# Moving the prompt's window-attention scores and softmax ahead of the first sample pair's score sums

## The edit

In DVE's program the scaling of the FoX output, the copy of the turned convolution rows, the norm of the samples' convolution rows and the copy of the turned SWA queries and keys now stand ahead of the samples' own-row terms, and `row_max(1)` stands ahead of `sample_add(0)`. PE turns the SWA queries and keys and multiplies the scores before it turns the first pair's maximum. ACT does `softmax(1)` before `sample_exp(0)`. `probs_out(1)` on DVE stands ahead of `sample_add(2)`. `sample_values(0)` still stands ahead of `turn_p(1)` on PE, and SP's program is the same. Nothing is computed differently.

```diff
@@ -751,8 +751,8 @@
                     act.activation(small[0:64, 0:1], small[0:64, 0:1], ACT.Exp, scale=-0.5).then_inc(S("mix_r"), 1)
                     act.wait_ge(S("qk_turned"), V("qk_turned", 1))
                     act.activation(qkT[:, :, 0:P], ps[:, 4, :].rearrange("p (t n) -> p t n", t=4), ACT.Copy).then_inc(S("qk_act"), 1)
+                    softmax(1)
                     sample_exp(0)
-                    softmax(1)
                     probs_out(1)
 
                     act.wait_ge(S("mix_ss"), V("mix_ss", 2))
@@ -1208,6 +1208,19 @@
                         stt(oms[:, j, :], ps[0:OROWS, 7, 0:GW], den, C("head_block", OROWS), ALU.mult, ALU.mult).then_inc(S("oms"), 1)
 
 
+                    attend_scale(0, 256)
+                    dve.wait_ge(S("ck_turned"), V("ck_turned", 2))
+                    dve.tensor_copy(ck[:, 1, 0:512], ps[:, 6, :])
+                    dve.tensor_copy(ck[:, 1, 512:896], ps[:, 7, 0:384]).then_inc(S("ck_dve"), 1)
+                    dve.wait_ge(S("s_silu"), V("s_silu", 1))
+                    dve.memset(small[64:96, 0:1], 1.0)
+                    ch(tt2(cv[0:64, 7, :], cv[0:64, 8, :], cv[0:64, 8, :], ALU.mult))
+                    red(small[0:64, 0:1], cv[0:64, 7, :], AX.X, ALU.add).then_inc(S("mix_ss"), 1)
+                    dve.wait_ge(S("qk_turned"), V("qk_turned", 1))
+                    dve.tensor_copy(qkT[:, :, P:L], ps[:, 5, :].rearrange("p (t n) -> p t n", t=4)).then_inc(S("qk_dve"), 1)
+                    dve.wait_ge(S("mix_r"), V("mix_r", 1))
+                    ts(cv[:, 8, :], cv[:, 8, :], small[0:96, 0:1], C("q_scale", 96), ALU.mult, ALU.mult).then_inc(S("s_conv"), 1)
+
                     own = v_own[:, 0, 0:GW]
                     for k, (qc, kc) in enumerate(((QB_, KB_), (QA, KA))):
                         ch(tt2(own, smp[:, qc:qc + GW], smp[:, kc:kc + GW], ALU.mult))
@@ -1219,27 +1232,13 @@
                     dve.memset(v_own[:, :, GW:GW + 1], 1.0)
                     ch(dve.tensor_copy(v_own[:, 0, 0:GW], smp[:, VB_:VB_ + GW]))
                     dve.tensor_copy(v_own[:, 1, 0:GW], smp[:, VA:VA + GW]).then_inc(S("v_own"), 1)
+                    row_max(1)
                     sample_add(0)
-                    attend_scale(0, 256)
                     sample_add(1)
-                    dve.wait_ge(S("ck_turned"), V("ck_turned", 2))
-                    dve.tensor_copy(ck[:, 1, 0:512], ps[:, 6, :])
-                    dve.tensor_copy(ck[:, 1, 512:896], ps[:, 7, 0:384]).then_inc(S("ck_dve"), 1)
                     dve.wait_ge(S("lf_sb"), V("lf_sb", 3))
                     sample_bias(0)
-
-                    dve.wait_ge(S("s_silu"), V("s_silu", 1))
-                    dve.memset(small[64:96, 0:1], 1.0)
-                    ch(tt2(cv[0:64, 7, :], cv[0:64, 8, :], cv[0:64, 8, :], ALU.mult))
-                    red(small[0:64, 0:1], cv[0:64, 7, :], AX.X, ALU.add).then_inc(S("mix_ss"), 1)
                     sample_top(0)
                     sample_shift(0)
-                    dve.wait_ge(S("mix_r"), V("mix_r", 1))
-                    ts(cv[:, 8, :], cv[:, 8, :], small[0:96, 0:1], C("q_scale", 96), ALU.mult, ALU.mult).then_inc(S("s_conv"), 1)
-
-                    dve.wait_ge(S("qk_turned"), V("qk_turned", 1))
-                    dve.tensor_copy(qkT[:, :, P:L], ps[:, 5, :].rearrange("p (t n) -> p t n", t=4)).then_inc(S("qk_dve"), 1)
-                    row_max(1)
 
                     dve.wait_ge(S("ck_act"), V("ck_act", 2))
                     dve.wait_ge(S("ck_dve"), V("ck_dve", 1))
@@ -1260,8 +1259,8 @@
                     ch(tt2(kb2[0:B, 0:GW], smp[:, VD:VD + GW], smp[:, VD:VD + GW], ALU.mult))
                     red(small[0:B, 26:27], kb2[0:B, 0:GW], AX.X, ALU.add).then_inc(S("mix_ss"), 1)
                     sample_out(0)
+                    probs_out(1)
                     sample_add(2)
-                    probs_out(1)
                     attend_scale(1, 0)
                     dve.wait_ge(S("mix_r"), V("mix_r", 2))
                     for t in range(NT):
@@ -1679,8 +1678,6 @@
                     pe.wait_ge(S("ck_act"), V("ck_act", 2))
                     pe.wait_ge(S("rope"), V("rope", 2))
                     pe.wait_ge(S("ck_dve"), V("ck_dve", 1))
-                    turn_max(0)
-                    spread_max(0)
                     for t in range(NT):
                         for c in range(4):
                             ins = tr(ps[:, 4 + t, c * P:(c + 1) * P], tok[:, t, c * P:(c + 1) * P], ident)
@@ -1690,6 +1687,8 @@
                     pe.wait_ge(S("o_att"), V("o_att", 1))
                     scores(1, lambda a: qkT[:, a, :], lambda a: qkT[:, 2 + a, :]).then_inc(S("scores"), 1)
 
+                    turn_max(0)
+                    spread_max(0)
                     sample_values(0)
                     turn_p(1)
                     values(1, VA)
```

## The computation

```python
def mix_sample(h, past_k, past_v, past_logf, swa_k, swa_v, gdn_s, gdn_conv, lw):
    ...
    ka_all = jnp.concatenate([swa_k, ka], axis=1)
    va_all = jnp.concatenate([swa_v, va], axis=1)
    o_a = combine_by_denominator([dilated_sample(qa, ka_all, va_all, wb, w, d) for (w, d) in DILATED_PATTERNS])
    ...
    o_b = fox_attend(qb, kb_all, vb_all, cum_t, cum_t[:, :, past:], pos)
    o_c, s_c, conv_c = gdn_branch(qc, kc, vc, ac, bc, gdn_conv, gdn_s, conv_w, a_log, dt_b)
    o_d, v_d = gmlp_branch(ud, vd, ws, bs, gv)
    y = merge_groups(o_a, o_b, o_c, zc, o_d, out_g, w_out)
```

## The kernel as it stood

| what | value |
|---|---|
| median of 3 runs | 1551.33 us (1549.21 to 1551.56) |
| the profiled execution, its own time | 1548.85 us |
| its span | 1547.0 us |
| busy over the span: PE, DVE, ACT, POOL | 85%, 60%, 39%, 15% |
| chain that ended last: PE, DVE, issue, SP queue, POOL | 68%, 16%, 6%, 3%, 3% |
| 354 to 425 us (71 us), busy PE, DVE, POOL | 37.0, 48.3, 35.0 us |
| granted PE clock in 354 to 376, 376 to 396, 396 to 425 us | 0.61, 0.70, 0.62 |

### Its profile

How to read it: one execution, slowest core, us unless ns; L and a number is a source line. 1 busy time by engine, 2 the same in 40 slices (tenths; PEclk the granted TensorE clock), 3 DMA queues, 4 the chain that set the end, 5 groups by cost and what they waited for, 6 DMA issues and landing times.

```text
span 1547.0 us, 27736 instructions
## 1 busy us (share of the span) xinstructions
PE 1315.4 (85%) x9864; PEld 1218.1 (79%) x9864; DVE 926.5 (60%) x1524; ACT 600.7 (39%) x1023; POOL 233.4 (15%) x232
## 2 busy tenths in 40 slices
PE   6999979984696479999989999799756757799998
PEld 5999979963375379999989999799534636799996
DVE  4766455478654756664476654555866555666643
ACT  4664453243000255443556544434410003544444
POOL 1000011017341330000110000200444331200000
PEclk9999989976587589999989999899657967899998
DMA  6565563545462244555646645454355513355563
GB/s 222 178 194 156 168 201 113 156 127 167 130 182 65 75 131 141 187 180 150 192 139 188 190 147 171 146 168 138 97 179 170 157 43 110 109 180 178 159 172 99
DMA packets 286118, 234.14 MB, mean 151 GB/s; under 512 B 19898, under 2 KB 282018, under 8 KB 286056
## 3 DMA queue, kind: packets, MB, share of 16 engines
q1 hardware_dynamic: 286056, 233.37, 49.7%
HBM read 228.65 MB, written 5.37 MB: 151 GB/s over the span
## 4 chain that ended last, share of the span: by engine, by line
PE 68%; DVE 16%; issue 6%; SPq 3%; POOL 3%; ACT 2%; DMA 2%; DVEq 0%; POOLq 0%; ACTq 0%
PE ps L1445 19%; PE ps L1446 19%; PE ps L1447 19%; DVE wlo L919 2%; POOL kslot L888 2%; PE ps L1673 2%; DVE nlo L966 2%; DVE s L1166 1%; PE ps L1762 1%; DVE yt L949 1%; ACT whi L600 1%; SPq L431 1%; PE ps L1761 1%; DMA raw<-in_w_in_dram 1%; PE ps L1809 1%
## 5 line engine op out<-in xcount | busy, mean ns | idle before, releaser
L1445 PE MATMUL ps<-nhi,whi 128*128 128x264 f32 x1936 | 562.8, 291 | 44.6 <-DVE nlo L966 34.1
L919 DVE TENSOR_TENSOR wlo<-raw,whi 128x1024 fp32r<-128x1024 f32 (+2 forms) x376 | 395.2, 1092 | 274.4 <-ACT whi L600 274.0
L1446 PE MATMUL ps<-nlo,whi 128*128 128x264 f32 x1936 | 557.1, 288 | 0.0
L1447 PE MATMUL ps<-nhi,wlo 128*128 128x264 f32 x1936 | 556.3, 287 | 0.0
L1445 PEld LDWEIGHTS ps<-nhi,whi 128*128 128x128 f32 x1936 | 373.6, 193 | 51.6 <-DVE nlo L966 27.2
L600 ACT ACTIVATE whi<-raw 128x1024 fp32r<-128x1024 f32 (+2 forms) x376 | 336.9, 945 | 188.6 <-PE ps L1447 112.3
L1446 PEld LDWEIGHTS ps<-nlo,whi 128*128 128x128 f32 x1936 | 373.8, 193 | 0.2
L1447 PEld LDWEIGHTS ps<-nhi,wlo 128*128 128x128 f32 x1936 | 371.7, 192 | 0.0
L1445 PE MATMUL ps<-hhi,whi 128*128 128x264 f32 x704 | 201.9, 287 | 9.1 <-DVE hlo L936 9.1
L1447 PE MATMUL ps<-hhi,wlo 128*128 128x264 f32 x704 | 200.8, 285 | 0.0
L1446 PE MATMUL ps<-hlo,whi 128*128 128x264 f32 x704 | 200.3, 285 | 0.0
(11 more groups left out here) (334 smaller groups left out, 1415.3 us busy)
## 6 DMA issues: line engine op xcount, KB each, us to landing
raw<-in_ffn_gate_dram SPq DMA_DIRECT2D x44, 1024.0 KB, 5.3
raw<-in_ffn_up_dram SPq DMA_DIRECT2D x44, 1024.0 KB, 5.3
raw<-in_ffn_down_dram SPq DMA_DIRECT2D x64, 704.0 KB, 4.6
raw<-in_w_in_dram SPq DMA_DIRECT2D x24, 1024.0 KB, 5.8
kslot<-in_cache_fox_k_dram SPq DMA_DIRECT2D x128, 128.0 KB, 2.7
vslot<-in_cache_fox_v_dram SPq DMA_DIRECT2D x128, 128.0 KB, 2.5
raw<-in_w_out_dram SPq DMA_DIRECT2D x8, 1024.0 KB, 5.2
kslot<-in_state_swa_k_dram SPq DMA_DIRECT2D x32, 128.0 KB, 2.7
```

The lines of the kernel that those rows point to most:

```text
L919: tt2(wlo[s][:, a:b], raw[s][:, a:b], whi[s][:, a:b].bitcast(F32), ALU.subtract).then_inc(S(f"w_lo{s}"), 1)
L1445: mm(out, wh, hi_, start=first, stop=False)
L1446: mm(out, wh, lo_, start=False, stop=False)
L1447: return mm(out, wl, hi_, start=False, stop=last)
```

## Timing with the edit

The edit cost 0.53% of the run time.

The changed kernel took 1558.69 us (median of 19 runs, 1552.01 to 1564.16), the kernel before 1550.93 us (19 runs, 1548.80 to 1552.86). The ratio is 1.0053, with a 95% interval of 1.0045 to 1.0061: 7.8 us slower.

A forecast was written before the change was run, and what follows sets the result against it. The mixer's end was taken as set by a chain between DVE, PE and POOL, with SP's in-order queue feeding the key slots. Levels 4 to 5 us later, 9 us over two layers, on 1551.3 gave 1560.5 us, range 1555 to 1567.

The forecast's parts named there:

- The main cause: SP's in-order queue: later first-pair sums start sample 2's keys late, sample 4's near 415 instead of 401.20 us; DVE waits.
- The delay: On DVE, the first pair's score sums, which ended at 356.88 us, end near 371, some 14 us later.
- The step on the SWA output: End of SWA chain: output 1 to 4 us later, since PE's `sample_values(0)` still stands ahead of `turn_p(1)`.
- The step on the levels: After DVE's sum for sample 4: the levels, whose first masked product stood at 429.94 us, begin 4 to 5 us later.
- The other side: SWA output chain alone sets the end, keys have slack: 6 us kept per layer, 1539 us; faster by over 0.2%: 0.06.

## Afterwards

### Why the prediction was right, and where a step was not

The forecast was 1560.5 us (1555 to 1567), slower; the kernel took 1558.69 us, 7.8 us over the 1550.93 us of before.

**The main cause was named and is shown.** The change puts the first pair's score sums behind the SWA row maximum. These sums free the key slots. So SP's in-order queue began the keys of sample 2 11.3 us later, counted from a common mark early in the mixer (the start of DVE's L1156). Nearly the whole delay reached sample 4, because the 44 us of issues and page reads between them do not shrink (44.3 us before, 44.1 after). DVE then waited 7.64 us in the first layer and 4.98 us in the second for POOL's products of sample 4; before, it had not waited. Two runs isolate this. With the page numbers of samples 4 and 5 read in the queue's idle time, and no other engine's program touched, the changed kernel waited no more and took 1545.39 us, 13.3 us less. The same move in the kernel before, which had no such wait, gave only 3.7 us (by the ratio) to 6.0 us (by the medians), so 7 to 10 of the 13.3 us go with the wait, and the change had cost 7.8. With the order of before kept and only the queue held until the SWA scores were done, the kernel took 1567.22 us against 1550.30. A third run, with the first sum alone moved back ahead of the turned queries and keys, took 1548.50 us.

**The delay was a little too large in the sum.** The forecast said that the first pair's sums, and with them sample 2's keys, come 14 us later; it was 11.3 us from the mark. The samples' own-row terms on DVE were counted at 7 us; before, beside a busy POOL, they had taken 7.5 us (346.31 to 353.76 us). After, they took 4.6 us (359.65 to 364.25 us), the last ones after POOL had finished at 363.2 us. Also POOL began 8.5 us after sample 4's first issue, where 10.4 us was taken over from before. Samples 6 and 7 were said to have slack for the delay: in the first layer they had it, in the second DVE waited 1.04 us for sample 6.

**The step on the SWA output failed.** It was to come 1 to 4 us later, because PE's products with the first pair's values still stood ahead of its turned probabilities. It came 3.3 us earlier in the first layer (44.4 against 47.7 us after the mark) and 0.2 us earlier in the second. PE did start the first pair's values 3.4 us later (30.4 against 27.0 us after the mark in the first layer). But before, PE then stood waiting for DVE's copy of the turned probabilities (L1139), which stood behind a sum of 3.2 us, and with `probs_out(1)` ahead of `sample_add(2)` it no longer did. The timeline of PE at the first product with these probabilities, before and then after:

```profile
386.33 0.66 PE L1627 MATMUL ps<-tok,ptr 128*128 128x64 f32 x2 [6.29 <-DVE ptr L1139]
```

```profile
388.25 0.43 PE L1626 MATMUL ps<-tok,ptr 128*128 128x64 f32 x2 [0.69 <-ACT ptr L719]
```

That moved the start of these products forward by 0.8 us in the first layer (41.4 against 42.2 us after the mark) and by 0.2 us in the second (42.9 against 43.1). The other 2.5 us of the first layer are the granted clock: from their start to the output took 3.0 us there, against 5.5 us in the first layer before and in the second layer of both kernels. The same holds for the triangular set-up, 4.6 us sooner in the first layer and 0.3 us later in the second: PE's 247 products ahead of it took 39.36 us at a granted clock of 0.69 against 44.52 at 0.61, and in the second layer 46.11 at 0.55 against 41.49 at 0.60. What the order alone gains up to there was not separated from the clock.

**The step on the levels failed too, and a missing term made up for it.** The first level of the triangular inverse was to begin 4 to 5 us later. It began 1.2 us sooner in the first layer and 1.3 us later in the second. In the first layer the 7.6 us of the key wait were met by 4.6 us of the earlier set-up, 2.5 us of set-up operations beside an idle POOL (3.68 us for three against 6.13), and 1.8 us for which DVE had waited for PE before the first level's masked product and now did not. In the second, 5.0 us of wait and 0.3 us of a later set-up met 2.3 and 1.8 us of these. The loss came behind it: from the first level's masked product to the last pair's output took 74.67 us against 69.79, and 73.54 against 70.33. The granted clock there was 0.78 and 0.81, against 0.84 in both layers before, and DVE's busy time was the same (33.42 against 33.49 us in the first layer), so POOL's later products did not slow it there. PE had stood idle for 5.19 us when the first level's products began in the first layer. The timeline of PE after shows pairs of products every 0.42 to 0.43 us, the pace of the lower level, 1.2 GHz (granted clock 0.50 from 431.54 to 436.54 us):

```profile
432.28 0.80 PE L1760 MATMUL ps<-ys,tt 128*128 128x128 f32 x2 [5.19 <-DVE ys L1329]
432.87 0.64 PE L1761 MATMUL ps<-tt,ys 128*128 128x128 f32 x2
433.29 0.63 PE L1760 MATMUL ps<-ys,tt 128*128 128x128 f32 x2
433.72 0.63 PE L1761 MATMUL ps<-tt,ys 128*128 128x128 f32 x2
```

and before, at the same place, every 0.22 us once under way, the pace at 2.4 GHz:

```profile
431.41 0.50 PE L1761 MATMUL ps<-ys,tt 128*128 128x128 f32 x2
431.74 0.39 PE L1762 MATMUL ps<-tt,ys 128*128 128x128 f32 x2
431.97 0.39 PE L1761 MATMUL ps<-ys,tt 128*128 128x128 f32 x2
432.19 0.39 PE L1762 MATMUL ps<-tt,ys 128*128 128x128 f32 x2
```

The Trainium skill, "TensorE: Matmul & The Clock Gate", section "What's actually happening", states that the array's clock is gated to half when PE has been idle and opens again when it is busy. The rows of the first layer agree: after, the products at the slow pace follow the 5.19 us of idle time; before, PE was busy from 427.83 us on and they ran at the fast pace. In the second layer PE had been idle for 2.29 us, and the first five pairs there ran at the fast pace before the clock fell.

So of the 8.2 us that the two mixers lost in the traces, 8.1 lie in the levels (4.9 and 3.2) and 0.1 ahead of them, and a forecast from durations taken at the higher clock has no term for them. The right total is in part luck: the place of the loss was wrong. How far the key wait causes the slower levels is shown only in part. Of the first layer's 4.9 us, 1.5 lie in the first level, right behind the wait (11.48 against 10.01 us); the next three levels took the same time as before, and 1.6 and 1.8 us come from 38 us on, in the fifth level (10.90 against 9.27 us, granted clock 0.84 against 1.00) and behind the last. Over all the traced kernels the stretch of the levels took 69.3 to 71.7 us where DVE had not waited for sample 4's keys, 69.8 us after a wait of 2.4 us, and 70.9 to 75.9 us after waits of 5.0 to 7.6 us. So longer waits go with slower levels, but a wait of 5.0 us was followed by 70.9 us in one execution and by 73.5 us in another. What set the clock in the later levels, and how much it would cost without a wait, stays open.

**The other side.** The rival, that the keys have slack and the earlier row maximum is kept (1539 us), is excluded by the held queue, which cost 16.9 us. Nor is that gain there when the keys come in time: with the page numbers read early the new order took 1545.4 us and the old order 1545.0. In the first layer it was 3.3 us ahead at the set-up and lost 2.7 us of that within it, beside POOL's products.

### What to carry to other kernels

Before an operation is moved back, look at which semaphore it raises and which queue waits on it. A queue that works in order and without gaps passes a late start on to its later transfers (here 11.0 of 11.3 us), and the price appears at the first consumer without slack, here 60 us further on. Where such a queue sits idle, put work that needs no semaphore, such as reading page numbers, into the gap: that alone took the median of the kernel before from 1551.0 to 1545.0 us (ratio 0.9976, 0.9959 to 0.9993). Compare stages from a mark inside each trace, since two executions can differ by some us before the change acts. And read every layer with its granted clock before a stage's gain is put down to the order: here the set-up came 4.6 us sooner in one layer and 0.3 us later in the other.

### What the runs showed of the hardware that was not expected

- DVE and POOL slow each other on SBUF operations with two inputs. DVE's 128x1024 product took 1.23 us with POOL idle and 2.17 us beside POOL's products; POOL's took 1.24 us each (4.96 for four) and 1.97 (7.89 for four). The Trainium skill, "SBUF — State Buffer", section "SBUF: two separate sides", states that a DVE operation with two SBUF inputs and a GpSimd operation that reads SBUF share a port pair as an exclusive lock, and that the one that starts first has it for the whole instruction. The rows go the same way, though not the whole distance: strict turns of the two would give 1.23 and 1.24, so 2.47 us, for each, and 1.97 and 2.17 us were measured.
- Reading 16 page numbers kept SP's queue from issuing for 9.7 us (391.5 to 401.2 us before), longer than the 6.6 us in which it issues a sample's keys (356.91 to 363.47 us). With the reads moved ahead, the stretch from sample 2's to sample 4's first issue fell from 44.1 to 35.6 us.
- The changed kernel spread more from run to run, 12.2 us from lowest to highest against 4.1 us before. The order of before with early page reads spread as much, 12.0 us, so this does not come from the new order alone. Why was not tried; the PE clock in the levels differs between the two layers of one execution too (0.78 and 0.81 in the changed kernel).
